# Sums of streamed conditioning weights one pair later, a convolution spread over five heads, and one norm's squares in another buffer

### Which function is being tuned?

```python
for l in range(DEPTH):                                  # first block, DEPTH = 2
    mod_l = jnp.split((sc @ w_ada[l] + b_ada[l])[:, None, :], ADA_CHUNKS, axis=-1)   # sc = silu(c)
    ...
    h = ffn_half_step(h, mod_l[0], mod_l[1], mod_l[2], g_ffn1[l], w_ffn1_in[l], w_ffn1_out[l])
    hn = modulate(rms_norm(h, g_mix[l]), mod_l[3], mod_l[4])
    q_lat, kv_lat, k_pe, sg_in, cv_in = jnp.split(hn @ w_mix_in[l], splits, axis=-1)
    ...                                                 # attention of 8 heads, spatial gating
    cv = short_conv(cv_in, w_conv[l])                   # b_gate * conv3(c_gate * xin), width 256
    h = h + mod_l[5] * merge_groups(attn, sg, cv, g_out[l], w_mix_out[l])  # an rms_norm of each
    h = ffn_half_step(h, mod_l[6], mod_l[7], mod_l[8], g_ffn2[l], w_ffn2_in[l], w_ffn2_out[l])
def ffn_half_step(h, shift, scale, gate, g, w_in, w_out):
    a, b = jnp.split(modulate(rms_norm(h, g), shift, scale) @ w_in, 2, axis=-1)
    return h + FFN_RESIDUAL_WEIGHT * gate * ((jax.nn.silu(a) * b) @ w_out)
```

### What does the change do?

Three parts. In `swiglu` the sum of a fed block (and the turn, copy and add behind it) is placed one pair later; the feeding on VectorE is unmoved. The norm ahead of layer 3 writes its squares to a free stretch of `mix` instead of `arena`, and ScalarE's wait for the end of all updates of `h` goes; each chunk still waits for its own update. In `heads` the convolution's projections take five heads instead of six, in another order; VectorE makes the taps in four pieces of two operations, each at the end of a head; the convolution's squares, sums, root and scaling, and the rows of the output projection that go beside them, come one head earlier.

```diff
--- before.py
+++ after.py
@@ -74,8 +74,8 @@
 
 FM_BEFORE = QC + KC + 1
 AT_GATE, AT_SGU, AT_KEYS, AT_QUERIES, AT_CV = FM_BEFORE, (FM_BEFORE + 2, FM_BEFORE + 4), FM_BEFORE + 3, FM_BEFORE + 5, FM_BEFORE + 8
-CV_ORDER = ((1, 0), (2, 0), (0, 0), (1, 1), (2, 1), (0, 1))
-CV_BEFORE, CV_HEADS = 1, 6
+CV_ORDER = ((1, 0), (2, 0), (1, 1), (2, 1), (0, 0), (0, 1))
+CV_BEFORE, CV_HEADS = 1, 5
 CV_BESIDE = len(CV_ORDER) - CV_BEFORE
 AT_VALUES = AT_CV + CV_BEFORE
 U_MIX = AT_VALUES + 1
@@ -527,6 +527,8 @@
             return ph.kind in ("values", "gating") or ph.kind == "norm" and ph.what in ("q_lat", "kv_lat", "sg", "cv")
 
         def squares(ph):
+            if ph.what == "norm1" and ph.layer == 3:
+                return mix[:, 1280:5376].rearrange("p (c n) -> p c n", n=TOK)
             at = {"q_lat": 25, "kv_lat": 28, "sg": 21, "cv": 23, "attn": 0}.get(ph.what, 24)
             return arena[:, at:at + ph.chunks, :]
 
@@ -544,7 +546,7 @@
 
         def fed_block(ph, j):
 
-            block, part = divmod(j - 2, 4)
+            block, part = divmod(j - (3 if ph.kind == "swiglu" else 2), 4)
             return block if part == 3 and 0 <= block < ph.ada else None
 
         def fed_places(block):
@@ -1253,7 +1255,7 @@
                         at = i * SPOTS + spot
                         for u, k in conv[len(conv) * at // spots:len(conv) * (at + 1) // spots]:
                             convolved(u, k)
-                    elif i == HEADS - 2:
+                    elif i == CV_HEADS:
                         if spot == 0:
                             pe.wait_ge(norm_scaled, cvn.at.scaled)
                             pe.wait_ge(acc_evacuated, evac + CV_BESIDE)
@@ -1261,20 +1263,22 @@
                             m = mix1_row(out, k, m_)
                             if (k, m_) == gate_rows_[0]:
                                 m.then_inc(weights_used, 1)
-                        if spot == 3:
+                        if spot == SPOTS - 1:
 
                             pe.wait_ge(norm_sq, cvn.at.sq + 4)
                             norm_sums(cvn)
+                    elif i == CV_HEADS + 1:
+                        if spot == 2:
+                            norm_roots(cvn, 0)
+                        if spot == 4:
+                            pe.wait_ge(norm_scaled, attn.at.scaled)
+                        if spot >= 4:
+                            mix1_row(out, *last_rows[spot - 4])
                     else:
                         if spot == 0:
-                            norm_roots(cvn, 0)
                             norm_sums(attn, range(3))
-                        if spot == 1:
-                            pe.wait_ge(norm_scaled, attn.at.scaled)
-                        if spot:
-                            for k, m_ in last_rows[len(last_rows) * (spot - 1) // (SPOTS - 1):
-                                                   len(last_rows) * spot // (SPOTS - 1)]:
-                                mix1_row(out, k, m_)
+                        for k, m_ in share(last_rows[2:]):
+                            mix1_row(out, k, m_)
 
                 def iteration(i, last):
 
@@ -1623,8 +1627,6 @@
                     act.wait_ge(norm_sum, ph.at.sum)
 
                 link(act.activation(root_table[:, :], eps[0:1, :], ACT.Sqrt))
-                if s.src is h and s.bank == 2 and last_down(ph).which == "mlp":
-                    act.wait_ge(h_ready, ph.at.h)
                 for c in range(ph.chunks):
                     if s.src is h:
                         h_wait(act, ph, c)
@@ -1836,17 +1838,20 @@
 
                 def iteration(i, last):
                     turned(i, 0)
+                    if i == CV_HEADS + 1:
+                        std_of(cvn)
+                        link(act.activation(root_table[:, :], eps[0:1, :], ACT.Exp))
                     if tiles > 2:
                         exps(ph, i, 2)
                         turned(i, 1)
                         exps(ph, i, 3)
-                        if i == HEADS - 2:
+                        if i == CV_HEADS:
                             cv_squares()
                         act.wait_ge(pv_ready, i * (tiles // 2) + (T0 // 2 + 1))
                         turned(i, 2)
                         if not last:
                             exps(ph, i + 1, 0)
-                    elif i == HEADS - 2:
+                    elif i == CV_HEADS:
                         cv_squares()
                     if last:
                         link(act.activation(root_table[:, :], eps[0:1, :], ACT.Sqrt))
@@ -1855,11 +1860,8 @@
                         if tiles == 2:
                             exps(ph, i + 1, 0)
                         exps(ph, i + 1, 1)
-                    if i == HEADS - 2:
-                        std_of(cvn)
-                        link(act.activation(root_table[:, :], eps[0:1, :], ACT.Exp))
-                    if 1 <= i <= CV_BESIDE:
-                        convolved(i - 1)
+                    if i < CV_BESIDE:
+                        convolved(i)
                     if i % 2 == 0 and i:
                         act.wait_ge(attn_done, ph.at.head + i + CREDIT)
                         square(attn, i // 2 - 1)
@@ -2457,40 +2459,40 @@
                 part = lambda j, cb: cv[:, 2 * j + cb, 0:ph.tokens].rearrange("p (s t) -> p s t", s=hs)
                 conv_out = lambda cb: merged[:, 6 + cb, 0:ph.tokens].rearrange("p (s t) -> p s t", s=hs)
 
-                def convolution(cb):
-
-                    dve.wait_ge(acc_evacuated, evac + 3 * cb + 2)
+                def taps(cb, first):
+
                     z, y = zc[:, cb, 0:hs, :], conv_out(cb)
-                    link(tt(z[:, :, 1:LAT + 1], part(1, cb), part(2, cb), ALU.mult))
                     w = lambda k: col("w_conv", l, 3 * cb + k)
-                    link(dve.tensor_scalar(y, z[:, :, 0:LAT], w(0), None, ALU.mult))
-                    link(stt(y, z[:, :, 1:LAT + 1], w(1), y, ALU.mult, ALU.add))
-                    link(stt(y, z[:, :, 2:LAT + 2], w(2), y, ALU.mult, ALU.add))
-
-                def gated(cb):
-
-                    dve.wait_ge(acc_evacuated, evac + 3 * cb + 3)
-                    return tt(conv_out(cb), conv_out(cb), part(0, cb), ALU.mult)
+                    if first:
+                        dve.wait_ge(acc_evacuated, evac + 2 * cb + 2)
+                        link(tt(z[:, :, 1:LAT + 1], part(1, cb), part(2, cb), ALU.mult))
+                        link(dve.tensor_scalar(y, z[:, :, 0:LAT], w(0), None, ALU.mult))
+                    else:
+                        link(stt(y, z[:, :, 1:LAT + 1], w(1), y, ALU.mult, ALU.add))
+                        link(stt(y, z[:, :, 2:LAT + 2], w(2), y, ALU.mult, ALU.add))
 
                 def convolved(i):
 
-                    if i == 2:
-                        convolution(0)
-                    if i == 3:
-                        link(gated(0))
-                    if i == 5:
-                        convolution(1)
-                    if i == HEADS - 2:
-                        gated(1).then_inc(cv_done, 1)
-                    if i == HEADS - 1:
-                        s = norm_spec(cvn)
-                        rows = cvn.tokens // 4
-                        dve.wait_ge(norm_std, cvn.at.std + 1)
-                        dve.reciprocal(rstd[0:rows, 0, :], std[0:rows, :]).then_inc(norm_rstd, 1)
-                        dve.wait_ge(norm_spread, cvn.at.rstd + 1)
-                        for c in range(cvn.chunks):
-                            stt(s.dst[:, c, 0:cvn.tokens], s.src[:, c, 0:cvn.tokens], s.gain(c, 0),
-                                PS[:, s.bank, 0:cvn.tokens], ALU.mult, ALU.mult).then_inc(norm_scaled, 1)
+                    if 1 <= i < CV_HEADS:
+                        taps((i - 1) // 2, i % 2 == 1)
+
+                def gated():
+
+                    dve.wait_ge(acc_evacuated, evac + len(CV_ORDER))
+                    for cb in range(2):
+                        ins = tt(conv_out(cb), conv_out(cb), part(0, cb), ALU.mult)
+                    ins.then_inc(cv_done, 1)
+
+                def convolution_norm():
+
+                    s = norm_spec(cvn)
+                    rows = cvn.tokens // 4
+                    dve.wait_ge(norm_std, cvn.at.std + 1)
+                    dve.reciprocal(rstd[0:rows, 0, :], std[0:rows, :]).then_inc(norm_rstd, 1)
+                    dve.wait_ge(norm_spread, cvn.at.rstd + 1)
+                    for c in range(cvn.chunks):
+                        stt(s.dst[:, c, 0:cvn.tokens], s.src[:, c, 0:cvn.tokens], s.gain(c, 0),
+                            PS[:, s.bank, 0:cvn.tokens], ALU.mult, ALU.mult).then_inc(norm_scaled, 1)
 
                 def normalized(i, t):
 
@@ -2512,23 +2514,26 @@
                     ins.then_inc(attn_done, 1)
 
                 def iteration(i, last):
-                    if last:
-                        convolved(i)
                     normalized(i, 0)
                     if i:
                         outs(i - 1)
                     normalized(i, 1)
```

(7 more changed lines are left out.)

### What did one profiled run look like?

The page is one execution under the profiler, slowest core; times in us unless marked ns, Lnnn a source line. Parts: engine busy times, 40 slices in busy tenths (PEclk is TensorE's granted clock), DMA queues, the critical chain, the costliest instruction groups (busy, mean ns, idle before and its releaser), DMA issues.

```text
span 3388.7 us, 40497 instructions
## 1 busy us (share of the span) xinstructions
PE 3253.5 (96%) x15214; PEld 2462.0 (73%) x15214; DVE 1849.0 (55%) x3731; ACT 631.4 (19%) x1365; POOL 160.0 (5%) x306
## 2 busy tenths in 40 slices
PE   7999999999999999999999899999999999999999
PEld 5888855548888888888667786444488887466887
DVE  4887832538887788777254502355288554154100
ACT  2000023321000010000341002355210001254100
POOL 0000000000000000000000100000000000000000
PEclk9999999999999999999999999999999999999999
DMA  7554422115554345543316744211155222321443
GB/s 266 168 173 155 149 69 69 31 50 166 170 164 160 101 167 168 166 159 98 114 44 224 229 132 156 63 50 56 32 167 162 81 87 69 126 76 62 153 151 105
DMA packets 115042, 422.72 MB, mean 125 GB/s; under 512 B 13024, under 2 KB 16224, under 8 KB 112832
## 3 DMA queue, kind: packets, MB, share of 16 engines
q1 hardware_dynamic: 75232, 265.32, 24.6%
q0 software_dynamic: 39360, 154.03, 14.3%
q10 hardware_dynamic: 288, 1.09, 0.1%
HBM read 418.29 MB, written 1.31 MB: 124 GB/s over the span
## 4 chain that ended last, share of the span: by engine, by line
PE 91%; DVE 4%; ACT 3%; issue 1%; DMA 1%; DVEq 0%; ACTq 0%; SPq 0%
PE PS L893 30%; PE PS L945 17%; PE PS L838 11%; PE PS L1385 6%; PE PS L1001 5%; PE PS L1376 3%; PE PS L966 2%; PE PS L1320 2%; PE PS L1240 1%; PE PS L1071 1%; PE PS L1455 1%; PE PS L1178 1%; PE PS L1466 1%; PE PS L742 1%; PE PS L821 1%
## 5 line engine op out<-in xcount | busy, mean ns | idle before, releaser
L838 PE MATMUL PS<-xn,ring 128*128 128x256 f32 (+1 forms) x1504 | 383.1, 416 | 5.2 <-ACT xn L1658 4.7
L838 PEld LDWEIGHTS PS<-xn,ring 128*128 128x128 f32 x1504 | 291.7, 195 | 97.1 <-issue 54.4
L893 PE MATMUL PS<-xn,ring 128*128 128x256 f32 x1312 | 304.7, 386 | 7.1 <-ACT xn L1649 7.1
L893 PEld LDWEIGHTS PS<-xn,ring 128*128 128x128 f32 x1312 | 250.8, 193 | 59.3 <-issue 23.1
L1385 PE MATMUL PS<-xn,arena 128*128 128x512 f32 (+1 forms) x640 | 263.6, 537 | 1.4 <-ACT arena L1881 1.4
L945 PE MATMUL PS<-xn,ring 128*128 128x256 f32 x752 | 223.7, 379 | 0.0
L2170 DVE SCALAR_TENSOR_TENSOR mix<-arena,cond,mix 128x1024 f32<-128x1024 f32 x182 | 222.6, 1277 | 0.0
L945 PE MATMUL PS<-arena,ring 128*128 128x256 f32 x784 | 202.1, 380 | 0.3
L945 PE MATMUL PS<-xn 128*128 128x256 f32 x752 | 193.0, 379 | 0.0
L1001 PE MATMUL PS<-arena,ring 128*128 (+1 forms) x864 | 186.8, 379 | 0.0
L1001 PEld LDWEIGHTS PS<-arena,ring 128*128 128x128 f32 x864 | 164.2, 190 | 22.3
(11 more groups left out here) (321 smaller groups left out, 4909.6 us busy)
## 6 DMA issues: line engine op xcount, KB each, us to landing
ring<-stream SPq DMA_DIRECT2D x500, 512.0 KB, 3.7
arena<-fed_w POOLq DMA_DIRECT2D x200, 512.0 KB, 3.9
arena<-pair_m POOLq DMA_DIRECT2D x8, 1536.0 KB, 7.0
mix<-fed_w POOLq DMA_DIRECT2D x24, 512.0 KB, 4.0
arena<-pair_n POOLq DMA_DIRECT2D x8, 1024.0 KB, 5.2
mix<-gate_sums POOLq DMA_DIRECT2D x32, 256.0 KB, 4.4
mix<-na_bias POOLq DMA_DIRECT2D x8, 512.0 KB, 3.9
h<-xT SPq DMA_DIRECT2D x1, 1024.0 KB, 9.6
```

What stands on the lines that cost most here:

```text
L838: m = pe.matmul(PS[:, bank, 0:tokens], ring[:, s, k * P:(k + 1) * P], xn[:, k, 0:tokens], start=k == 0, stop=k == DC - 1)
L893: m = pe.matmul(out, weights, moving, start=k == 0, stop=k == 3)
```

### How long did it take before?

| | |
|---|---|
| time, median of 3 | 3380.84 us (3377.07 to 3382.51) |
| the profiled execution's own time | 3390.77 us |
| its span | 3388.7 us |
| TensorE busy | 3253.5 us (96%) |
| VectorE busy | 1849.0 us (55%) |
| ScalarE busy | 631.4 us (19%) |
| chain that ended last | 91% TensorE, 4% VectorE, 3% ScalarE, 1% DMA |
| mean DMA traffic | 125 GB/s |
| mean granted TensorE clock | 0.981 |

### Did it help?

New time over old: 0.9879, so faster.

The kernel takes 3340.98 us (median of 4 runs, 3340.32 to 3342.07); the kernel before took 3380.2 us in the same comparison (3377.07 to 3382.51). The ratio is 0.9879, with a 95% interval from 0.9868 to 0.9891: 39 us or 1.2% less by the medians, 41 us (37 to 45) by the ratio. The profiled execution itself took 3341.57 us, its span is 3339.5 us.

A forecast was written before the change was run, and what follows sets the result against it. The prediction took TensorE (96% busy) as the bound, so only its gaps and slow clock could give time: 3380.8 - 35 (sums) - 4 (norm) - 4 (attention) = 3338 us, range 3326 to 3355 us.

The forecast's parts named there:

- half clock: Layer 1's short up projection: 13 matmuls behind the sums took 4.97 us instead of 2.8, stretch granted 0.80.
- The sum of the first part: Layer 1's short up projection: sums one pair later give back 8.5 to 9 us a block, about 35 us for four.
- The way to the other side: Layer 1's up projection: weight transfers cannot exceed 222 GB/s, the first part gives nothing, time about 3390 us; slower 0.02.
- The norm ahead of layer 3: Ahead of layer 3: six of eight squares run under the last fold and update, TensorE idle 4.93 us; gain 4 us.
- The attention: Layer 0's waits of 6.9 us for probsT and 3.1 us for the reciprocal partly go; net 4 us, both layers.
- emptier late heads: Attention: heads 5 and 6 keep fewer filler matmuls; costing 10 us in the case of about 3390 us.

### Why was the prediction right, and which sizes were off?

**The main cause.** In layer 1's short up projection TensorE stood idle 5.46 us ahead of each of four conditioning sums, since VectorE finishes a block's last multiply-and-add that long after TensorE has finished the pair. With the sum one pair later and nothing else changed, the kernel took 34 us less (ratio 0.9901) of the 39 us of the whole change. The blocks of four pairs then came 29.7 us apart where they had come 37.8 us apart, and no wait for a sum was left.

**The clock's part.** A granted clock of 1.00 is 2.4 GHz; behind each wait TensorE ran at half of it for a while. The prediction put about 3 us for each block on this half clock. Measured: 2.5 to 2.7 us. With the four waits filled by 12 unneeded matmuls each (5.1 us of 5.46), and the sums as late as ever, the kernel took 10.8 us less (ratio 0.9968). The rest of the gain, four times 5.46 = 21.8 us, is the idle time itself; 21.8 + 10.8 = 32.6 us, against 32.0 us in the traces of that stage (276.6 before, 244.6 after). The Trainium skill, "TensorE: Matmul & The Clock Gate", section "HAM oscillation — how this bites in real kernels", describes the same pattern, a TensorE that falls back to half rate at every wait between two bursts and pays each time; the trace agrees for this wait: the four stretches of 12 us around the sums were granted 0.72 before, and 1.00 once filled.

**The sum of the first part.** 35 us were predicted, 8.5 to 9 for a block; 32 to 34 were measured, 8.1 for a block by the traces (from 37.8 to 29.7 us). The idle time of 5.46 us was right, and so were the 0.9 us that the sum itself gives back at full clock (1.9 to 1.0 us). The term that was too large is the half clock in the matmuls behind the sum. The prediction took 13 trace entries at 4.97 us and let them take 13 x 0.214 = 2.8 us at full clock, 2.2 us less; the unit of 16 entries behind the sum took 5.62 us before and 3.72 us after, 1.9 us less, and not 16 x 0.214 = 3.4 us after. The prediction also called an entry a matmul, where a matmul has two entries. A pair takes 32 x 0.214 = 6.9 us either way, so its sum wasn't touched by that.

**The way to the other side.** The prediction feared that the two streams of weights couldn't go from 222 to about 290 GB/s. They went to 284 GB/s with the DMA engines 84% busy, and TensorE waited for no weights in the stage. Four buffers of the second stream and eight of the first were enough.

**The norm ahead of layer 3.** 4 us predicted, from squares on ScalarE that no longer wait for the last update of `h`. The spread of the norm's root on TensorE starts 2.7 us after the last update where it started 6.9 us after it, so the chain is 4.2 us shorter in the trace. The stage up to it took 3.9 us less with this part alone and 2.4 us less with the whole change, where its first 40 us were granted 0.87, and 0.91 with this part alone. Alone, this part took 1 us less in the timed runs, with an interval from 4 us less to 3 us more: its size is shown by the traces only.

**The attention.** This is the step that was mis-sized most: 4 us were predicted, net, and with the attention part alone the kernel took 8.5 us less (ratio 0.9975, from 0.9964 to 0.9987). Two things were missing. First, the prediction counted the waits of layer 0 (6.9 and 3.1 us) and not the half clock around them, though it did so for the up projection. Over the stretch of layer 0's heads the granted clock had been 0.91 to 0.97 in six executions without the change; with it, it was 0.99 to 1.00, and the stage went from between 131.5 and 137.2 us to 123 to 124 us. With the attention part alone, TensorE's idle time in the stage fell by 5.4 us, and its busy time by 3 to 9 us with the same matmuls. Second, the two layers went opposite ways. The prediction had named the emptier late heads as a cost. In layer 0 they cost less than the rest gave. In layer 1, with half the tokens, a head has less matmul work, and TensorE waits 3.3 us (1.7 before) for the reciprocal of the convolution's norm, behind a table load of 1.28 us, a root and a reciprocal on two engines. Over the layer that is 0.8 us more of idle time; the half clock that follows makes it 2 to 4 us. For the load the Trainium skill, "ScalarE: Activation LUTs", section "What ACT_TABLE_LOAD costs", states some 1283 ns, and the trace agrees with 1.28 us.

**The total.** 3338 us predicted, 3341 us measured. The errors of the terms partly cancelled, and that is luck: 1 to 3 us too much for the sums, 4 to 5 us too little for the attention, and up to 3 us too much for the norm. The three parts alone gave 34, 8.5 and 1 us, together 43, as much as the predicted 35, 4 and 4; the whole gave 39 by the medians and 41 by the ratio (37 to 45), so the runs don't show that the parts help or hinder each other.

### What carries over to other kernels?

When TensorE waits for a side product that another engine makes beside it, place the consumer by when the product is really ready: here one unit pair later was free, since nothing needed the sum so soon, and it removed all four waits. Price a wait of TensorE in the middle of dense work at its idle time plus the half clock behind it (5.46 us idle cost 2.5 us more). For a shorter wait this is a chance and not a rule: waits of 2.0 us cost clock in two cases of four, and layer 1's attention before, with 6.5 us idle in pieces of at most 1.7 us, had full clock throughout. When filler work is moved to an earlier stretch of a loop, look at the shortest variant of the loop for the stretch that is left empty, and at the chain of root, reciprocal and spread that then stands alone there.

### What did the runs show of the hardware?

- The same idle time of 2.0 us, four times in one execution at the same place of the program, was followed by half clock twice and by full clock twice (windows of 12 us granted 0.86 and 1.00), in the run with each sum half a pair later. The wait of 5.46 us was followed by it all four times (windows of 12 us granted 0.72 each).
- Executions of one kernel differ in this. It goes with a spread that was not expected of a program with one core and fixed waits: the kernel before took from 3376.7 to 3391.6 us over 18 runs in one set, and the attention of layer 0 alone took 131.5 to 137.2 us in six traces. The idle time in that stage was 11.8 us each time; the granted clock over it went from 0.93 to 0.97. The whole change's four runs lay within 2 us of each other, but with only the four waits filled ten runs still lay 8.4 us apart, so that fewer waits make the time steadier isn't shown.
- Unneeded matmuls in a wait made the kernel faster: 48 of them, 10.8 us less.
- Two streams of 512 KB transfers together moved 284 GB/s for 28 us at a time, with the DMA engines 84% busy, without a wait of TensorE for weights.
